# Attention steps taken two at a time in a two-layer encoder kernel on eight cores

## The edit

`run_steps` now walks through the steps in twos: the fronts of steps i and i + 1, the late work and fill of both, then the backs of steps i - 2 and i - 1. Before, each round had the front of i, its late work and fill, and the back of i - 3. `look` is no longer used. Both lists of steps (160 and 92) have even length.

```diff
--- before.py
+++ after.py
@@ -501,33 +501,45 @@
         unfinished = []
 
         def run_steps(steps, fill, look):
+            def front(i):
+                st = steps[i]
+                if st.get("pre"):
+                    st["pre"]()
+                st["bank"] = take(rot("S", SB))
+                st["ps"] = rot("P", range(6))
+                st["p_gate"] = pv_of_slot[st["ps"]]
+                st["pm"] = tick("pm")
+                put("front", st=st)
+                now[0] = i
+
+            def between(i):
+                if late and late[0][0] <= i:
+                    late.popleft()[1]()
+                fill.run(steps[i]["fill"])
+
+            def back(i):
+                st = steps[i]
+                g = st["group"]
+                first = "bank" not in g
+                if first:
+                    g["bank"] = take(rot("O", OB), True)
+                st["pv_at"] = tick("pv")
+                pv_of_slot[st["ps"]] = st["pv_at"]
+                put("back", st=st, first=first, vt=[[vt_at[name] for name in pv[4]] for pv in st["pv"]])
+                if st["last"]:
+                    g["sums"] = st["pv_at"]
+                    g["post"](g)
+
             n = len(steps)
-            for i in range(n + look):
+            for i in range(0, n + 2, 2):
                 if i < n:
-                    st = steps[i]
-                    if st.get("pre"):
-                        st["pre"]()
-                    st["bank"] = take(rot("S", SB))
-                    st["ps"] = rot("P", range(6))
-                    st["p_gate"] = pv_of_slot[st["ps"]]
-                    st["pm"] = tick("pm")
-                    put("front", st=st)
-                    now[0] = i
-                    if late and late[0][0] <= i:
-                        late.popleft()[1]()
-                    fill.run(st["fill"])
-                if i >= look:
-                    st = steps[i - look]
-                    g = st["group"]
-                    first = "bank" not in g
-                    if first:
-                        g["bank"] = take(rot("O", OB), True)
-                    st["pv_at"] = tick("pv")
-                    pv_of_slot[st["ps"]] = st["pv_at"]
-                    put("back", st=st, first=first, vt=[[vt_at[name] for name in pv[4]] for pv in st["pv"]])
-                    if st["last"]:
-                        g["sums"] = st["pv_at"]
-                        g["post"](g)
+                    front(i)
+                    front(i + 1)
+                    between(i)
+                    between(i + 1)
+                if i >= 2:
+                    back(i - 2)
+                    back(i - 1)
             late_flush()
 
         def e_rep(h, off, width, rep):
```

## The computation

```python
D_MODEL, BATCH, SEQ, DEPTH = 1024, 8, 2048, 2
HEAD_DIM, N_HEADS_A, N_HEADS_B, N_KV_B = 64, 8, 8, 2
DILATED_PATTERNS = ((128, 1), (512, 4), (2048, 16))   # (window, dilation)
WINDOW_B = 128
...
for l in range(DEPTH):
    h = rmsnorm(x, norm_mix_g[l])
    proj = jnp.einsum('bsd,de->bse', h, w_in[l])
    qa, ka, va, qb, kb, vb, ga, gb = jnp.split(proj, split_points, axis=-1)
    ...                                            # RMS norm of every head of qa, ka, qb, kb
    ya = dilated_mixer(qa, ka, va, biases_a)       # three patterns, joined by their denominators
    yb, _ = banded_attention(qb, kb, vb, bias_b, WINDOW_B, WINDOW_B, sink=sink_b[l])
    merged = sigmoid(ga) * (ya @ w_branch_a[l]) + sigmoid(gb) * (yb @ w_branch_b[l])
    x = x + merged @ w_out[l]
    ...                                            # SwiGLU, then the per-layer embedding
```

## Where the time went without the edit

| | us |
|---|---|
| time, median of 3 runs | 2433.84 |
| lowest and highest of the 3 | 2198.57 and 2545.8 |
| profiled execution, its own time | 2198.85 |
| span of its slowest core | 2197.3 |
| PE busy | 2070.3 (94%) |
| DVE busy | 1160.8 (53%) |
| ACT busy | 938.9 (43%) |
| L1227 scores of the dilated heads, PE busy, 896 matmuls | 127.7 |
| L1245 sums of all heads, PE busy, 1080 matmuls | 195.5 |

### Its profile

One profiled execution on the slowest core, in us unless ns is written; L12 is line 12 of the kernel. 1 busy time (PEld: TensorE's weight loads), 2 busy tenths in 40 slices (PEclk: granted clock), 3 DMA queues, 4 the chain that ended last, 5 costly groups with the idle time before them and its releaser, 6 DMA issues.

```text
span 2197.3 us, 33595 instructions; the slowest of 8 cores (2189.4 to 2197.3 us)
## 1 busy us (share of the span) xinstructions
PE 2070.3 (94%) x10912; PEld 1016.3 (46%) x10912; DVE 1160.8 (53%) x1963; ACT 938.9 (43%) x1523; POOL 179.7 (8%) x193
## 2 busy tenths in 40 slices
PE   5888889999999999999988887999999999999998
PEld 1565543444444444444446555444444444444443
DVE  3788888655511221125866888886544113211376
ACT  4688888433311001113656888874423110011232
POOL 4110000110010001000130100001100100010000
PEclk9999999999999999999999999999999999999999
DMA  8651314592663304431253413237653721162103
GB/s 229 109 71 30 59 20 59 120 149 39 97 83 38 39 1 59 62 39 29 82 126 73 56 33 50 39 59 142 117 85 41 101 39 20 13 88 30 31 28 134
DMA packets 226753, 149.23 MB, mean 68 GB/s; under 512 B 88667, under 2 KB 204539, under 8 KB 226555
## 3 DMA queue, kind: packets, MB, share of 16 engines
q0 software_dynamic: 143920, 85.01, 30.2%
q1 hardware_dynamic: 82668, 62.09, 9.5%
HBM read 211.07 MB, written 21.00 MB: 106 GB/s over the span
## 4 chain that ended last, share of the span: by engine, by line
PE 85%; ACT 6%; issue 4%; DVE 3%; DMA 2%; ACTq 0%; POOL 0%; DVEq 0%; SPq 0%; POOLq 0%
PE ps L1281 28%; PE ps L1186 15%; PE ps L1294 14%; PE ps L1267 5%; PE ps L1256 5%; PE ps L1306 4%; PE ps L1227 4%; PE ps L1245 4%; PE ps L1197 2%; ACT YP L1382 2%; DMA ring<-w_in 2%; PE ps L1176 1%; PE ps L1315 1%; PE ps L1207 1%; ACT scr L1372 1%
## 5 line engine op out<-in xcount | busy, mean ns | idle before, releaser
L1281 PE MATMUL ps<-hT,ring 128*128 128x512 bf16 x2816 | 608.8, 379 | 0.0
L1186 PE MATMUL ps<-hT,ring 128*128 128x512 bf16 x1856 | 487.4, 384 | 10.2 <-DMA ring<-w_in 6.6
L1281 PEld LDWEIGHTS ps<-hT,ring 128*128 128x128 bf16 x2816 | 275.6, 98 | 332.2
L1414 ACT ACTIVATE scr<-ps 128x512 f32<-128x512 f32 x176 | 95.5, 595 | 629.9 <-PE ps L1281 629.8
L1585 DVE TENSOR_TENSOR G<-ps,scr 128x512 bf16<-128x512 f32 x176 | 113.4, 686 | 465.6 <-PE ps L1281 465.6
L1382 ACT ACTIVATE YP<-ps 128x512 bf16<-128x512 f32 x504 | 290.1, 591 | 100.0 <-PE ps L1227 94.5
L1294 PE MATMUL ps<-G,YP 128*128 128x512 bf16 x1408 | 305.2, 379 | 0.0
L1186 PEld LDWEIGHTS ps<-hT,ring 128*128 128x128 bf16 x1856 | 181.7, 99 | 179.7 <-issue 22.4
L1498 DVE TENSOR_TENSOR YP<-YP,Ebuf 128x512 bf16<-128x512 bf16 x504 | 203.2, 419 | 38.5 <-ACT YP L1382 35.2
L1245 PE MATMUL ps<-YP,G 128*128 128x128 bf16 (+2 forms) x1080 | 195.5, 270 | 29.5 <-DVE YP L1498 11.6
L1294 PEld LDWEIGHTS ps<-G,YP 128*128 128x128 bf16 x1408 | 137.7, 98 | 166.2
(11 more groups left out here) (92 smaller groups left out, 1885.7 us busy)
## 6 DMA issues: line engine op xcount, KB each, us to landing
X<-x SPq DMA_DIRECT2D x16, 1024.0 KB, 14.1
ring<-w_in POOLq DMA_DIRECT2D x26, 512.0 KB, 9.0
YP<-w_ffn_down POOLq DMA_DIRECT2D x8, 1408.0 KB, 17.8
ring<-w_ffn_gate POOLq DMA_DIRECT2D x20, 512.0 KB, 8.3
ring<-w_ffn_up POOLq DMA_DIRECT2D x20, 512.0 KB, 10.3
ring<-w_in POOLq DMA_DIRECT2D x8, 1024.0 KB, 12.0
ring<-w_out POOLq DMA_DIRECT2D x8, 1024.0 KB, 11.9
xscr<-X SPq DMA_DIRECT2D x8, 1024.0 KB, 4.2
```

The costliest lines, as they stand in the source:

```text
L1186: mm = e.matmul(psb[bank["b"]][:, :], lhsT=it["lhsT"], rhs=it["rhs"], start=(k == 0), stop=(k == 7))
L1281: mm = e.matmul(psb[bank["b"]][:, :], lhsT=it["W"][:, wi, k, it["mi"] * 128:(it["mi"] + 1) * 128], rhs=hc(k, n), start=(k == 0), stop=(k = ...
```

## On the chip

The edit hardly moved the run time (+0.24%).

| | before | after |
|---|---|---|
| time, median of 20 runs, us | 2200.14 | 2202.44 |
| after / before | | 1.0024, 95% interval 1.0013 to 1.0035 |
| span of the eight cores in the profiled execution, us | 2189.4 to 2197.3 | 2195.0 to 2200.8 |

The kernel became slower by about a fifth of a per cent. The ratio leaves out the executions in which the cores of a die ran for longer at a lower granted clock (9 of the 20 before, 2 of the 20 after, and 2 of the 3 behind the median of 2433.84 us that was known first); the medians of the others are 2198.95 and 2202.38 us, 3.4 us apart.

The account below looks back on a forecast made before the run. TensorE, ScalarE and VectorE were taken to share the limit, with 72 us of PE idle the most to win. Cost about 16 us less gain about 12 gave 2198.85 + 4 = 2203 us, range 2170 to 2250.

Parts of the forecast that it names:

- 16 us of costs: Both layers: statistics matmuls ahead of their squares, 5 us a layer, and second scores' banks, 3 us a layer; about 16 us.
- 12 us of gains: Stalls ahead of the sums, waits on DVE: shorter waits estimated at 10 to 15 us over both layers, about 12 taken.
- the sum's scope: Dilated and windowed stretches: PE idles 72 us in all, the most a new order can win; cost about 16, gain about 12.
- the wait for the multiply of P: Ahead of the sums: some of the L1498 waits, 5.1 us, should shrink, within the gain of 10 to 15 us.
- this copy gets a step more: Between groups of sums: four steps apart instead of three, about 1.26 us more for the copy; L1505's 5.1 us should shrink.
- statistics matmuls come too soon for their squares: Fill of two steps: some 0.7 us for perhaps one in five of 36 units, 5 us a layer.
- the second score of a pair waits more for its bank: Scores in twos: the second has 0.4 us less slack for its bank, an estimated cost of 3 us a layer.
- nothing is saved at a switch between kinds of work: PE's sums, scores and fill: already follow each other at about 0.22 us per 512 columns, stalls apart, so no saving.
- The strongest way to the slower side: Dilated stretches: paired bursts make PE wait 0.15 us more in 320 steps, 48 us, 2247 us; slower by over 2%: 0.17.

## Looking back

### Why the prediction was wrong, though its total came near

The forecast was 2203 us: the 2198.85 us of the profiled execution, plus 16 us of costs, less 12 us of gains. Measured were 2202.44 us and a ratio of 1.0024 (1.0013 to 1.0035), a small but real loss. (Against the median of 2433.84 us that was known then, 2203 reads as a gain; the sum started from 2198.85.) That the total came within 1 us of the measured time was luck: its terms were sized on rows of the dilated stretches, which came out 1.45 us shorter where 4 us of loss were forecast, and the windowed stretches, 3.4 us longer, had no term of their own.

The main cause of the loss: in the windowed stretch the sums, taken in twos and one round behind their scores, come too soon for the multiply of P when DVE has a burst of other work ahead of it. The first 48 windowed steps went from 53.85 to 55.33 us in layer 1 and from 53.71 to 55.61 in layer 2 (core 1). With the windowed steps alone in twos the kernel took 1.0023 of the time before (interval 1.0004 to 1.0043). With the dilated steps alone in twos the windowed stretch of layer 1 was at 140.1 us again, where the change has 141.8, and the interval of the ratio held 1. With the twos kept and the sums four steps behind, the listed waits for the multiply in that stretch went from 6.0 us to none (core 6) and the first 48 steps took 53.17. With scores alone in twos and at least the old distance they took 53.92, with sums alone in twos and a shorter distance 56.24.

How much of it is distance alone is less clear. In matmuls of PE the change moved a windowed sum only from 18 to 17 behind its score (0.22 us), and lost 0.7 us in every 18 steps. Twos with 26 or 27 matmuls between took 53.17 us for the first 48 steps, single steps with 23 took 52.19. So the twos want a longer distance than single steps do, and the change gave them a slightly shorter one. No run took single steps 17 matmuls behind.

- The step that failed first is the sum's scope. The windowed stretches were given 6.4 and 8.3 us of idle time and then had no cost of their own; that the sums there stand in the next round of two was not priced. They hold all of the loss, 1.6 and 1.8 us.
- The second step that failed is the wait for the multiply of P. Some of it was to shrink together with the wait for the copy that empties a bank of sums. It grew everywhere on the cores read: in the dilated stretches from 4.8 to 7.6 us in layer 1 and from 3.7 to 7.9 in layer 2 (core 6), in the windowed one from 1.3 to 6.2 (core 1).
- That this copy gets a step more, so that its wait shrinks, was right. On core 6 the waits for it, 5.5 us in the dilated stretch of layer 1 and 6.8 in layer 2, are gone, which is the 12 us of the gain. But they were not saved. The stretches shrank by 1.05 and 0.4 us, and the listed waits of the one in layer 1 came to 26.0 us before and after: those for the multiply grew by 2.8, and new ones came for the values' fill (L1209: 2.4 for a square, 1.5 for a bank). The place of the wait moved, and the time stayed. ACT and DVE are 84 to 85% busy there, and PE waits for whichever of their results is next.
- That statistics matmuls come too soon for their squares, for 5 us a layer, held in direction and not in size. In layer 1 their waits went from 8.9 to 9.0 us on core 6, where the values' matmuls had 2.4 us of it, and to 11.2 on core 1; in layer 2 from 9.0 to 11.1 on both. The cost is 2.1 to 2.5 us a layer.
- That the second score of a pair waits more for its bank, for 3 us a layer, was wrong in sign for the whole change. Waits of scores for the exponential fell, in the dilated stretch from 5.6 to 3.6 us and in the windowed one from 3.7 to 0.8. They rose where the halves were taken apart: to 11.9 us with the sums in twos and the scores still single.
- That nothing is saved at a switch between kinds of work was right. The score matmuls' busy time fell from 127.7 to 105.8 us with no time saved.
- The strongest way to the slower side, 0.15 us in each of 320 dilated steps, did not happen: those stretches did not get longer.

The dilated saving of about 1 us in layer 1 has the clock beside it as a rival. Core 6 shows a granted clock of 0.91 from 124 to 144 us before and after, and from 184 to 204 us before only. That second window before and then after (us, PE, PEld, DVE, ACT and POOL busy, then the clock):

```profile
184.00:204.00 20.00, 16.39 (x138) 11.15 (x139) 17.87 (x33) 17.36 (x32) 0.00 (x0) 0.91 0.18 40
```

```profile
184.00:204.00 20.00, 14.87 (x135) 10.11 (x135) 17.84 (x33) 18.47 (x36) 0.00 (x0) 1.00 0.15 34
```

A clock of 0.91 over 20 us is 3.6 us at 1.2 instead of 2.4 GHz, which costs up to 1.8 us, more than the saving. But cores with the same clock over the whole stretch can be compared. Two cores of the kernel before with a granted clock of 0.983 took 199.4 and 199.5 us; three cores after with 0.982 or 0.983 took 198.3 to 198.4. So about 1 us goes with the order. Four cores after had 0.991 and took 197.6 to 198.2, up to 0.8 us less again. With the dilated steps alone in twos the eight cores fell into two groups, 197.7 to 198.8 us and, at 0.974, 200.7. In layer 2 the scatter, 201.5 to 206.4 us before, is too large to tell such a saving.

What stays open: which DVE work has to move for the twos to pay. No run changed the order of DVE's own work, so that the burst ahead of the multiply is the cause is argued and not shown by itself: it rests on the timeline (3.4 us of other work in one such place) and on the runs that changed the distance.

### What to carry to other kernels

When steps are grouped, write down for each wait how much other work stands between producer and consumer, before and after, on both engines, and do it for every kind of step that uses the loop: sums three single steps behind and sums one round of two behind differ by one matmul on PE (18 and 17), and the second lost 1.3 to 1.7 us in 48 steps. A wait that disappears is a gain only if the engine behind it has room; with three engines at 84 to 87% in the first dilated stretch, 26.0 us of waits stayed 26.0, though the 5.5 us for one kind of copy were gone. And measure a pipelined engine by distances between starts over a repeating pattern: the listed idle time showed 1.0 of 1.5 us here.

### What the runs showed of the hardware

Short gaps of PE don't show as idle. At full clock matmuls of 512 columns start 0.216 us apart and are shown 0.38 us long, so up to 0.16 us is hidden each time. The Trainium skill, "TensorE: Matmul & The Clock Gate", section "Wait — 56ns, not 53.3ns?", gives 215.7 ns for that distance, and the trace agrees.

Some stretches repeat closely from core to core: the windowed stretch of layer 1 before the change took 140.1 to 140.3 us on eight cores, though its granted clock was 0.99 on six of them and 1.00 on two. A change of 1.6 us in it is far outside that, while the whole kernel's time needed 20 runs to show 0.24%. A deeper fall shows: in layer 2 of the kernel with the dilated steps alone in twos, the stretch's first 12 scores took 14.1 us on a core at 0.84 and 13.3 on one at 0.98.
